# k's low score product summed in PSUM, one bias instruction per head pair, and new job orders in a hybrid pooling and attention layer

**Profiler page.** The page is one execution under the profiler, slowest core; times in us unless marked ns, Lnnn a source line. Parts: engine busy times, 40 slices in busy tenths (PEclk is TensorE's granted clock), DMA queues, the critical chain, the costliest instruction groups (busy, mean ns, idle before and its releaser), DMA issues.

```text
span 112.1 us, 1824 instructions; the slowest of 8 cores (109.8 to 112.1 us)
## 1 busy us (share of the span) xinstructions
PE 97.9 (87%) x641; PEld 88.7 (79%) x641; DVE 87.2 (78%) x142; ACT 66.1 (59%) x143; POOL 58.7 (52%) x56
## 2 busy tenths in 40 slices
PE   4899999999799999995999949999599999999500
PEld 3498799999689999994789739999586888899500
DVE  0424858783979998978999999999999809969780
ACT  4307497668999876379988937699682136000020
POOL 3200000279689999995988816949957020005050
PEclk9999999999999999999999999999999999999996
DMA  2999999999875257889770019069303950000324
GB/s 67 244 248 310 311 296 320 342 255 248 248 228 190 38 218 184 298 268 284 155 243 15 0 22 335 23 197 276 91 0 85 279 197 0 6 0 0 127 106 141
DMA packets 6228, 19.32 MB, mean 172 GB/s; under 512 B 675, under 2 KB 1740, under 8 KB 6092
## 3 DMA queue, kind: packets, MB, share of 16 engines
q1 hardware_dynamic: 6220, 19.21, 58.1%
HBM read 18.15 MB, written 1.06 MB: 171 GB/s over the span
## 4 chain that ended last, share of the span: by engine, by line
PE 32%; DVE 28%; DMA 19%; issue 7%; ACT 6%; POOL 5%; SPq 0%; DVEq 0%; ACTq 0%
DMA w_stage<-weights 16%; PE acc L552 6%; PE acc L554 6%; PE acc L553 6%; PE acc L432 5%; DVE head_stage L918 4%; DVE w_lo L782 3%; DMA head_stage<-head 3%; DVE scores L830 3%; PE t_ps L598 3%; DVE scores L846 2%; DVE k L794 2%; POOL mix_lo L1077 2%; DVE rest L881 2%; DVE scores L836 2%
## 5 line engine op out<-in xcount | busy, mean ns | idle before, releaser
L432 PE MATMUL acc<-x_lo,w_hi 128*128 128x256 f32 (+5 forms) x136 | 38.8, 289 | 0.0
L432 PE MATMUL acc<-x_hi,w_lo 128*128 128x256 f32 (+5 forms) x136 | 38.7, 289 | 0.0
L432 PE MATMUL acc<-x_hi,w_hi 128*128 128x256 f32 (+5 forms) x136 | 37.6, 295 | 0.4 <-ACT x_hi L612 0.4
L1041 POOL TENSOR_TENSOR w_lo<-w_stage,w_hi 128x1024 fp32r<-128x1024 f32 x10 | 25.6, 2567 | 20.1 <-ACT w_hi L612 20.0
L432 PEld LDWEIGHTS acc<-x_hi,w_hi 128*128 128x128 f32 x136 | 25.8, 192 | 2.1 <-ACT x_hi L612 1.1
L432 PEld LDWEIGHTS acc<-x_hi,w_lo 128*128 128x128 f32 x136 | 26.2, 193 | 0.0
L432 PEld LDWEIGHTS acc<-x_lo,w_hi 128*128 128x128 f32 x136 | 26.2, 193 | 0.0
L612 ACT ACTIVATE w_hi<-w_stage 128x1024 fp32r<-128x1024 f32 x22 | 22.7, 1052 | 5.5 <-DMA w_stage<-weights 4.5
L782 DVE TENSOR_TENSOR w_lo<-w_stage,w_hi 128x1024 fp32r<-128x1024 f32 x12 | 15.6, 1318 | 3.4 <-ACT w_hi L612 3.2
L552 PE MATMUL acc<-w_hi,mix_hi 128*128 128x512 f32 (+1 forms) x32 | 11.9, 371 | 0.0
L554 PE MATMUL acc<-w_hi,mix_lo 128*128 128x512 f32 (+1 forms) x32 | 11.7, 366 | 0.0
(11 more groups left out here) (117 smaller groups left out, 200.4 us busy)
## 6 DMA issues: line engine op xcount, KB each, us to landing
w_stage<-weights SPq DMA_DIRECT2D x22, 512.0 KB, 5.5
head_stage<-head SPq DMA_DIRECT2D x7, 448.0 KB, 9.7
head_stage<-x_rows SPq DMA_DIRECT2D x1, 1024.0 KB, 7.3
head_stage<-ln_g SPq DMA_DIRECT2D x1, 512.0 KB, 5.2
head_stage<-ln_b SPq DMA_DIRECT2D x1, 512.0 KB, 6.9
out<-head_stage SPq DMA_DIRECT2D x1, 512.0 KB, 2.7
table_sb<-table SPq DMA_DIRECT2D x1, 390.5 KB, 14.2
bias<-scratch SPq DMA_DIRECT2D x2, 192.0 KB, 6.2
```

The lines of the kernel that those rows point to most:

```text
L432: return mm(to, w[:, i % RING, k * P:(k + 1) * P], x[:, k, first:], start=start, stop=stop)
L1041: tt_(out=w_lo[:, i % RING, :], in0=w_stage[:, (i - HT) % STAGES, :], in1=w_hi[:, i % RING, :].bitcast(F32), op=ALU.subtract).then_inc(w_s ...
```

**Starting point.**

- time, median of 3 runs: 113.12 us (113.06 to 113.72)
- the profiled execution: 114.15 us
- its span, first to last instruction, slowest core: 112.1 us (cores: 109.8 to 112.1)
- mean granted TensorE clock of that core: 0.991
- TensorE / VectorE / ScalarE / GpSimd busy: 97.9 / 87.2 / 66.1 / 58.7 us

**Reference program.**

```
h = x @ w_in                                   # 1024 -> 2304: u, g_pool, q, k, v, g_attn
y_pool = pool(u) @ pool_w * pool_scale * silu(g_pool)      # trailing means over 2, 4, 8, 16, minus u
scores = q . k * 64 ** -0.5 + bias[distance]   # 8 query heads, 2 key heads, window of 128
probs  = softmax(scores with one sink column per head)[..., :-1]
y_attn = (probs @ v) * silu(g_attn)
y = concat(y_pool, y_attn) @ w_out             # 1024 -> 1024
out = layer_norm(2 ** 0.25 * x + y) * ln_g + ln_b
```

**Patch.**

`scores.n.t` now writes one bank of `s_ps`, number t, with both halves of the queries side by side (2 x 192 columns). For each half there are two matmuls of 192 columns in place of one of 384: the second adds the product with k's low part to that with the high part in PSUM. VectorE makes one pass for each pair, `bias.n.t`, which scales, adds the bias and writes the scores; `add` is gone with the semaphore `low_biased`. Since the pairs take turns on the two banks, `scores.n.t` waits for the pass two pairs before, and not for that of the pair before. All five lists have a new order. The number of matmuls of the scores goes from 16 to 32, that of VectorE's passes from 16 to 8; everything else is computed as before.

```diff
--- before.py
+++ after.py
@@ -83,42 +83,41 @@
 
 
 SYNC_ORDER = jobs("""
-    weights.4 weights.5 table weights.6 row weights.7 weights.8 bias weights.9 weights.10
-    weights.11 weights.12 weights.13 weights.15 weights.14 weights.16 weights.17 resid
-    weights.18 weights.19 weights.21 weights.20 weights.22 norm weights.24 weights.23 weights.25
+    weights.4 weights.5 weights.6 row table weights.7 bias weights.8 weights.9 weights.10
+    weights.11 weights.12 weights.13 weights.14 weights.15 weights.16 norm weights.17 weights.18
+    resid weights.20 weights.19 weights.21 weights.22 weights.23 weights.24 weights.25
 """)
 TENSOR_ORDER = jobs("""
-    tile.u3.0 tile.u3.1 tile.a1.0 values scores.0.0 tile.a0.0 scores.0.1 tile.a0.1 tile.a1.1
-    scores.1.0 tile.q3.0 tile.q2.0 tile.q2.1 tile.q3.1 scores.1.1 transpose.0 tile.u2.0
-    tile.u2.1 tile.u1.0 tile.u0.0 scores.2.0 tile.a2.0 tile.u1.1 scores.2.1 weigh.0 tile.u0.1
-    transpose.1 tile.a3.0 tile.a2.1 scores.3.0 tile.a3.1 tile.p3.0 scores.3.1 transpose.2
-    weigh.1 tile.p3.1 tile.p2.0 tile.p2.1 linear.3 tile.p1.0 tile.p1.1 transpose.3 linear.2
-    weigh.2 tile.p0.0 linear.1 linear.0 tile.p0.1 weigh.3
+    tile.u3.0 tile.u3.1 values tile.a0.0 tile.a0.1 scores.0.0 tile.a1.0 scores.0.1 tile.a1.1
+    scores.1.0 tile.q2.0 scores.1.1 tile.q2.1 tile.q3.0 tile.q3.1 tile.u2.0 transpose.0
+    tile.u2.1 tile.u1.0 scores.2.0 tile.u0.0 scores.2.1 tile.u1.1 tile.a2.0 scores.3.0 weigh.0
+    transpose.1 tile.a3.0 tile.u0.1 scores.3.1 tile.a2.1 tile.a3.1 weigh.1 transpose.2 tile.p3.0
+    linear.3 tile.p2.0 tile.p3.1 tile.p2.1 tile.p1.0 transpose.3 weigh.2 tile.p1.1 linear.2
+    tile.p0.0 linear.1 tile.p0.1 linear.0 weigh.3
 """)
 SCALAR_ORDER = jobs("""
-    split.4 split.5 maps split.6 take.q0 split.7 take.k take.v take.q1 split.8 values take.u3
-    split.9 split.10 split.11 take.a0 exp.0 split.12 norm.0 take.a1 take.q2 high.0 split.13
-    take.q3 pooled.3 take.u2 split.14 exp.1 split.15 double split.16 norm.1 copy.0 pooled.2
-    high.1 take.u1 exp.2 take.u0 take.a2 split.17 mix.0 norm.2 take.a3 pooled.1 high.2 copy.1
-    split.18 take.p3 exp.3 take.p2 norm.3 pooled.0 gated.3 split.19 take.p1 high.3 mix.1 copy.2
-    gated.2 split.20 split.21 tail gated.1 take.p0 split.22 mix.2 copy.3 gated.0 mix.3 split.23
+    split.4 split.5 split.6 take.k take.v take.q0 take.u3 maps take.q1 values take.a0 split.7
+    pooled.3 split.8 take.a1 split.9 exp.0 split.10 split.11 norm.0 split.12 take.q2 take.q3
+    high.0 split.13 take.u2 exp.1 split.14 norm.1 double split.15 take.u1 copy.0 high.1 split.16
+    exp.2 split.17 pooled.2 take.u0 take.a2 norm.2 take.a3 split.18 high.2 copy.1 mix.0 exp.3
+    take.p3 take.p2 norm.3 pooled.1 gated.3 mix.1 high.3 pooled.0 copy.2 tail take.p1 gated.2
+    split.19 split.20 take.p0 mix.2 gated.1 gated.0 split.21 copy.3 mix.3 split.22 split.23
     split.24 split.25
 """)
 VECTOR_ORDER = jobs("""
-    split.4 constants maps take.q0 take.k take.q1 bias.0.0 add.0.0 bias.0.1 add.0.1 merge.0
-    max.0 split.9 take.a0 values total.0 bias.1.0 split.10 add.1.0 take.a1 bias.1.1 add.1.1
-    pooled.3 merge.1 max.1 low.0 take.q2 take.q3 rest_high.0 rest_low.0 bias.2.0 split.14
-    add.2.0 pooled.2 total.1 bias.2.1 add.2.1 merge.2 max.2 sum.0 low.1 rest_high.1 gate.0
-    bias.3.0 total.2 add.3.0 pooled.1 take.a2 rest_low.1 bias.3.1 add.3.1 low.2 take.a3 merge.3
-    max.3 take.p3 rest_high.2 split.18 total.3 pooled.0 gated.3 sum.1 rest_low.2 take.p2 gate.1
-    take.p1 gated.2 low.3 rest_high.3 sum.2 rest_low.3 gated.1 split.19 take.p0 gate.2 split.20
-    gated.0 split.21 tail split.22 sum.3 gate.3 split.23 split.24 split.25
+    split.4 constants take.k maps take.q0 pooled.3 take.q1 bias.0.0 bias.0.1 merge.0 max.0
+    values split.9 take.a0 total.0 split.10 take.a1 bias.1.0 bias.1.1 merge.1 max.1 take.q2
+    rest_high.0 take.q3 low.0 bias.2.0 total.1 bias.2.1 rest_low.0 split.14 merge.2 max.2 low.1
+    rest_high.1 rest_low.1 pooled.2 bias.3.0 total.2 sum.0 bias.3.1 merge.3 gate.0 max.3 take.a2
+    low.2 take.a3 sum.1 pooled.1 rest_high.2 rest_low.2 take.p3 total.3 split.18 gated.3 gate.1
+    pooled.0 take.p2 low.3 rest_high.3 take.p1 gated.2 rest_low.3 sum.2 gate.2 gated.1 split.19
+    take.p0 gated.0 split.20 split.21 sum.3 gate.3 split.22 split.23 split.24 tail split.25
 """)
 GPSIMD_ORDER = jobs("""
-    split.5 split.6 split.7 split.8 window.3 split.11 split.12 band_high.0 split.13 window.2
-    band_low.0 split.15 pooled.3 split.16 window.1 band_high.1 band_low.1 split.17 band_low.2
-    window.0 mix.0 pooled.2 band_high.2 gated.3 pooled.1 pooled.0 mix.1 band_high.3 gated.2
-    band_low.3 gated.1 mix.2 gated.0 mix.3
+    split.5 split.6 window.3 split.7 pooled.3 split.8 split.11 split.12 band_high.0 split.13
+    band_low.0 window.2 split.15 band_low.1 band_high.1 split.16 window.1 split.17 band_high.2
+    window.0 mix.0 band_low.2 pooled.2 mix.1 gated.3 band_low.3 pooled.1 pooled.0 gated.2
+    band_high.3 gated.1 mix.2 gated.0 mix.3
 """)
 
 
@@ -292,7 +291,6 @@
         mix_p_split = sem("mix_p_split")
 
         scores_ready = sem("scores_ready")
-        low_biased = sem("low_biased")
         biased = sem("biased")
         merged = sem("merged")
         max_ready = sem("max_ready")
@@ -492,14 +490,15 @@
                 if n == 0:
                     pe.wait_ge(k_low, 1)
                 pe.wait_ge(q_low, 2 * g + t + 1)
-                if n or t:
-
-                    pe.wait_ge(biased, 2 * n + t)
+                if n:
+
+                    pe.wait_ge(biased, 2 * n + t - 1)
                 for a in range(2):
                     query = b * P + a * SUB
                     q = q2[:, 2 * g + t, query // SUB, :, :].rearrange("p h q -> p (h q)")
-                    to = s_ps[:, a, 0:2 * SPAN].rearrange("p (l k) -> p l k", l=2)
-                    last = mm(to, q, k2[:, g, :, query:query + SPAN], start=True, stop=True)
+                    to = s_ps[:, t, a * SPAN:(a + 1) * SPAN]
+                    mm(to, q, k2[:, g, 0, query:query + SPAN], start=True, stop=False)
+                    last = mm(to, q, k2[:, g, 1, query:query + SPAN], start=False, stop=True)
                 last.then_inc(scores_ready, 1)
 
             def transpose(n):
@@ -815,7 +814,7 @@
                                op=ALU.subtract)
                 last.then_inc(v_low, 1)
 
-            def biased_low(n, t):
+            def biased_scores(n, t):
 
                 g = UNITS[n][1]
                 dve.wait_ge(scores_ready, 2 * n + t + 1)
@@ -827,13 +826,8 @@
 
                     dve.wait_ge(exp_ready, n)
                 pair_bias = bias[:, 2 * g + t, ::-1].unsqueeze(1).broadcast_to([P, 2, SPAN])
-                stt(out=scores[:, g, 2 * t:2 * t + 2, 0:SPAN], in0=s_ps[:, :, SPAN:2 * SPAN], scalar=SCALE,
-                    in1=pair_bias, op0=ALU.mult, op1=ALU.add).then_inc(low_biased, 1)
-
-            def biased_scores(n, t):
-                dve.wait_ge(low_biased, 2 * n + t + 1)
-                to = scores[:, UNITS[n][1], 2 * t:2 * t + 2, 0:SPAN]
-                stt(out=to, in0=s_ps[:, :, 0:SPAN], scalar=SCALE, in1=to, op0=ALU.mult, op1=ALU.add).then_inc(biased, 1)
+                stt(out=scores[:, g, 2 * t:2 * t + 2, 0:SPAN], in0=s_ps[:, t, 0:2 * SPAN].rearrange("p (a k) -> p a k", a=2),
+                    scalar=SCALE, in1=pair_bias, op0=ALU.mult, op1=ALU.add).then_inc(biased, 1)
 
             def merge(n):
                 b, g = UNITS[n]
@@ -994,7 +988,7 @@
                 tt_(out=pool_w_lo[:, :], in0=pool_w_sb, in1=pool_w_hi[:, :].bitcast(F32),
                     op=ALU.subtract).then_inc(pool_w_split, 1)
 
-            run = {"split": split, "take": take, "values": values, "bias": biased_low, "add": biased_scores, "merge": merge, "max": maximum,
+            run = {"split": split, "take": take, "values": values, "bias": biased_scores, "merge": merge, "max": maximum,
                    "total": total, "low": low, "rest_high": rest_high, "rest_low": rest_low, "sum": sum_parts, "gate": gate,
                    "pooled": pooled_part, "gated": gated, "maps": maps, "tail": tail, "constants": constants}
             for name, args in VECTOR_ORDER:
```

**Estimate beforehand.** TensorE was taken to bound the kernel, through its work and its waits ahead of 82 us. 2.9 us of waits won less 0.9 us of matmuls gave 2.0 us less, a median of 111.1 us, range 109.4 to 117.0.

**Outcome.** New time over old: 0.967, so faster.

| | before | changed kernel |
|---|---|---|
| time, median | 113.42 us (113.06 to 114.14, 4 runs) | 110.67 us (109.46 to 112.61, 4 runs) |
| ratio | | 0.967, 95% interval 0.957 to 0.977 |
| the profiled execution, its span | 114.15, 112.1 | 111.33, 109.4 (cores: 106.0 to 109.4) |
| first matmul of the output projection, cores 0 to 7 | 80.34 to 82.24 | 76.75 to 80.25 |

The account below looks back on a forecast made before the run.

Parts of the forecast that it names:

- The bound: Whole kernel: only TensorE's work and its waits ahead of 82 us can move the end; at most 7.6 us lost.
- Part 1: TensorE's score jobs: four 192-column matmuls of 0.115 us, a job 0.54 instead of 0.43, 0.9 us more over eight.
- Part 2: VectorE: eight passes of 556 ns go, 4.4 us, counting about fully only between 62 and 82 us.
- Part 3: TensorE's score jobs: no wait for the pair before; of 1.4 us only a few tenths won at once.
- Part 4: The new engine orders, laid out from 24.48 us: 4 us less with undisturbed durations, of which 2.0 us was kept.
- The axis: New lists laid out from 24.48 us with row durations: output projection near 78 instead of 82.21, 4 us less.
- I keep half of it: Discount on the 4 us from the laid-out orders, because durations vary and late links don't show: 2.0 us kept.
- The signs that were to show the prediction wrong: Score matmuls above 0.18 us each, or TensorE's waits ahead of the output projection staying at 5.4 us in sum.
- The table: SyncE loads it behind the wait for the bias row: later by at most about 1.5 us, ahead of constants and take.k.
- A dear narrow product: TensorE's score jobs: a 192-column matmul costs up to 0.2325 us, 4.6 us more over eight jobs; median 116.0; chance 0.3.
- The price of 0.34 us a matmul: TensorE's score matmuls, if narrow products fell back to four passes: 1.44 us a job, 8.1 us over eight jobs.
- That the waits move and nothing is won: TensorE's waits return at other places: 0.9 us more, 0.4 to 1.4 won, 113.1 us, within 0.5; chance 0.2.

Follow-up runs that it names:

- experiment 7: The changed kernel with one more 192-column matmul, its result overwritten, ahead of each group of two (16 matmuls): 111.50 us, ratio 0.964.
- experiments 2: The new score jobs and single passes in the five old orders, against the kernel before: 112.97 us, ratio 0.990.
- 4: The changed kernel with every VectorE pass over the scores done twice, same result: 115.06 us, ratio 1.006.
- experiment 6: The new score jobs and single passes in the old orders, but waiting for the pass of the pair before: 112.93 us, ratio 0.992.
- Experiment 8: The changed kernel with the old SYNC_ORDER alone, the table ahead of weights 6 and of the bias row: 112.50 us, ratio 0.979.
- 9: The changed kernel with constants moved behind take.k on VectorE: 109.64 us, ratio 0.963.
- experiment 5: The changed kernel, but scores.n.t waits again for the pass of the pair before: 119.64 us, ratio 1.053.

**Why the prediction was right, and where a step missed.**

The predicted 111.1 us lies 0.4 us above the measured 110.67, inside the range, on the side that was forecast. That it is so near is in part luck: by the ratio the gain was 3.3%, and 4.6% when run again, where 1.8% (2.0 us) had been forecast, and the steps below show errors that partly cancel. Two terms of the sum were mis-sized. I take its steps in order.

**The bound.** Right. The kernel ends with the output projection, 22.6 us long on core 0 after (76.75 to the last matmul at 99.35) and 22.8 before (82.21 to 105.02), and all that was won is its earlier start.

**Part 1, the matmuls of 192 columns.** The pace was right: 0.09 to 0.11 us measured, 0.115 taken. The trace bears out that below 256 columns the columns no longer set the pace, for at 0.44 ns a column 192 would have taken 0.092 and the steady distance is 0.11, with 0.09 only behind the first matmul of a job. By the Trainium skill (TensorE: Matmul & The Clock Gate, LDWEIGHTS) a load of 128 columns is an estimated 107 ns; the steady distance agrees with it, the 0.09 does not. That the load is what sets the pace fits, and no run shows it by itself. The job was put too high: 0.42 us against 0.54, because I added a switch of 0.08 us to it. The job of 0.43 us that I had read before was one at its dearest (41.89, with a transpose behind it); another, with a tile behind it, took 0.36. This is the kernel before:

```profile
35.74 0.52 PE L502 MATMUL s_ps<-k,q 128*128 128x384 f32 x2
36.10 0.28 PE L432 MATMUL acc<-x_hi,w_hi 128*128 128x256 f32 x1
```

So the term is 0 to 0.5 us in place of 0.9. That a microsecond of TensorE's work is one of time was not borne out in experiment 7, nor refuted.

**Part 2, the passes.** The passes that are left took 549 ns, as costed. VectorE's busy time fell by 8.7 us where 4.4 had been given, since other instructions took less time too. What the 4.4 us are worth depends on the order: about 1.1 us in the old one and all 4.4 or more in the new (experiments 2, 4 and 6). The sentence that nearly all counts between 62 and 82 us was argued from the old profile, and in the old orders the runs show less than a third.

**Part 3, the wait for the bank.** I priced it at a few tenths of the 1.4 us of the earlier trace rows. For the old orders that is near: nothing measurable (experiment 6). But this part stood in the sum as a small gain beside the orders, and in truth it is what carries them: without it the changed kernel takes 119.64 us. The price was read at the places where the old list had the jobs, and not where the new one puts them.

**Part 4, the orders, and the step that failed.** The axis gave 4 us, and "I keep half of it". That halving was the error. From the first tile to the output projection the six cores that kept their clock took 53.5 to 55.2 us, where they took 57.4 to 58.4 before: 2.9 to 4.3 less each, 3.5 in the mean (core 1 before had a mean clock of 0.96 from 36 to 82 us, so its 3.2 flatter the change). Core 4 gained 2.2 us, and core 5 lost 0.4. The axis came near with its durations from rows, on the cores that kept their clock, but with help: its 4 us had 0.9 for part 1 taken off, and with the 0 to 0.5 measured there it would have given 4.4 to 4.9. It was too good by about a quarter, not by half. The places on it: the wait ahead of scores.0.1 was given as 0.5 to 1.5 us and was 0.3; weigh.0 on core 5, which lost clock, came at 55.40 after a wait of 0.88 us for v's second copy, where near 54 and such a wait had been written; the output projection was expected near 78 by the axis, whose first tile is at 24.48, and by the distances above it comes at 78.0 to 79.6 on that axis on the six cores. What I had not put on it is the start at 28 us. The axis let k's copies begin at 24.9, 0.4 us after the first tile; they began 0.3 to 0.5 after it on six cores, but 1.3 after it on core 2 and 2.3 on core 5, where ScalarE stood 2.2 us for weights 6, and on cores 4 and 6 VectorE, which had stood 2.8 and 3.3 us for the table, came late to them. So take.v and take.k come just in time or just too late, and on two cores the wait cost the clock as well. That is why the slowest core gained less than the typical one, and why half of the axis came nearer to the time than its mechanism deserves: the medians moved by 2.8 us, the six cores that kept their clock by 3.5 in the mean. The signs that were to show the prediction wrong did not come: the score matmuls cost 0.11 us, and TensorE's loss between 27 and 82 us fell from 5.5 us to 3.0 on the slowest core.

**The table.** Called late by up to 1.5 us, ahead of constants and take.k: right, VectorE stood 3.2 us for it on core 5. I counted it as a cost without a gain. Experiment 8 shows that the new order of loads brings weights 6 and k's copies forward and is worth 1.9 us by the medians. It puts back the whole list of loads, so that how much of this is the table's place alone is not shown.

**The rivals.** A dear narrow product: refuted, 0.11 us against the 0.18 from which it would have decided. The price of 0.34 us a matmul, by four passes as for full float32, is refuted with it. The one pass of the reduced form agrees with the rows: 0.44 ns a column at a granted clock of 1.00, the 2.4 GHz level, is little more than one cycle for each column. That the waits move and nothing is won: refuted by the windows from 62 to 82 us, where 2.5 of 3.1 us of loss went; in a weaker form it is what happened near 28 us.

**What stays open.** How much of the gain in the new orders is the freed passes and how much the order can't be split into a sum: the edits need each other. From before, the score jobs alone bring 1.0 us (112.97), the orders alone cost 8.4 us (122.34 against 113.95 beside it), both bring 3.3 us by those medians. Whether 9 beats the changed kernel also stays open, and so does why instructions of one form on VectorE take such different times (the last step of a merge, 128x256, took 0.63 and 2.60 us on core 3 of the changed kernel).

**What to carry to other kernels.**

An edit that drops a wait or some work on a second engine should be priced at the places where the new order puts its jobs: here one wait was worth nothing in the old order and 9 us or more in the new one, and neither half of the change would have shown the gain alone. When queues are laid out by hand with durations from rows, ask which of the durations can differ, and don't halve the result on principle; look instead for jobs that arrive just in time, because these are what the slowest of eight cores misses. A second PSUM bank pays off as freedom to place the producer's next job close behind.

**What the runs showed that I had not expected.**

- fp32r matmuls of 192 columns, each with its own load of 128 stationary columns, start 0.11 us apart, nearly as those of 256 (0.12). 16 of them added to the kernel cost 0.9 us by the medians and 1.1 by the ratios, neither clear of nothing.
- The granted clock fell to 1.2 GHz on cores 4 and 5 after TensorE had been idle 2.2 and 1.7 us, and stayed at the full level on core 6 after 1.8 us, and on core 4 of the kernel before after 2.1 us. At half clock a 256-column matmul came every 0.21 us, for about 3 us. After the 6.19 us of idle time in experiment 5 the mean clock of the next 6.7 us was 0.69.
- The first tile behind the head of the kernel starts between 22.45 and 24.95 us on the eight cores of the changed kernel, and between 23.00 and 24.48 before. That is the head's own spread, and it is as large as some of the effects looked for, so a core is best compared by the distance from there.
- Dropping 4.4 us of passes lowered VectorE's busy time by 1.7 us in the old orders and by 7.4 us with the new ones (means of the cores), because the instructions beside them changed their durations.
